# The first expert's turned rows: products with a 0/1 matrix instead of the slot buffers

**Profile.** One profiled execution on the slowest core, in us unless ns is written; L12 is line 12 of the kernel. 1 busy time (PEld: TensorE's weight loads), 2 busy tenths in 40 slices (PEclk: granted clock), 3 DMA queues, 4 the chain that ended last, 5 costly groups with the idle time before them and its releaser, 6 DMA issues.

```text
span 1797.9 us, 20581 instructions
## 1 busy us (share of the span) xinstructions
PE 1581.0 (88%) x7316; PEld 1108.9 (62%) x7316; DVE 1054.4 (59%) x1687; ACT 829.1 (46%) x1255; POOL 141.5 (8%) x123
## 2 busy tenths in 40 slices
PE   6999778789999965999999499887999949999995
PEld 3885445346666743777776288544588736777763
DVE  4205786467230454999996421776521169999982
ACT  3412334246120453878775442343410257787762
POOL 0440000120000001000000144002000010000000
PEclk8999889899999987999999699998999979999996
DMA  9941554795021426999999213254202758999952
GB/s 384 301 162 36 187 186 167 259 327 185 3 94 58 176 106 248 376 401 389 406 383 344 102 48 109 94 196 183 94 1 97 293 221 342 390 406 389 403 207 79
DMA packets 92493, 396.85 MB, mean 221 GB/s; under 512 B 5452, under 2 KB 10374, under 8 KB 80134
## 3 DMA queue, kind: packets, MB, share of 16 engines
q1 hardware_dynamic: 78880, 345.46, 50.7%
q0 software_dynamic: 9664, 37.75, 6.4%
q10 hardware_dynamic: 3878, 12.68, 2.2%
HBM read 338.20 MB, written 57.67 MB: 220 GB/s over the span
## 4 chain that ended last, share of the span: by engine, by line
PE 77%; DVE 9%; DMA 7%; issue 3%; ACT 3%; POOL 1%; ACTq 0%; POOLq 0%; DVEq 0%; SPq 0%
PE banks L726 14%; PE banks L718 10%; PE banks L1091 6%; PE banks L1092 6%; PE banks L1093 6%; PE banks L1122 3%; PE banks L1123 3%; PE banks L1124 3%; DMA W<-in_w_mod 3%; PE banks L656 2%; PE banks L955 2%; PE banks L683 2%; DMA W<-in_w_in 2%; PE banks L811 2%; PE banks L936 1%
## 5 line engine op out<-in xcount | busy, mean ns | idle before, releaser
L1091 PE MATMUL banks<-W_r,arena_r 128*96 128x512 f32 x384 | 156.4, 407 | 3.4 <-ACT arena_r L1451 3.4
L2046 DVE TENSOR_TENSOR W_r<-W,H_r 128x1024 fp32r<-128x1024 f32 x128 | 148.2, 1221 | 3.3 <-ACT OL_r L1441 1.7
L1441 ACT ACTIVATE H_r<-W 128x1024 fp32r<-128x1024 f32 x128 | 124.9, 1054 | 0.5 <-issue 0.3
L1932 DVE TENSOR_TENSOR arena<-banks,arena 128x512 f32<-128x512 f32 (+1 forms) x32 | 17.8, 558 | 170.0 <-ACT arena L1394 170.0
L1394 ACT ACTIVATE arena<-banks 128x512 f32<-128x512 f32 (+1 forms) x32 | 15.7, 491 | 194.2 <-PE banks L726 113.7
L1092 PE MATMUL banks<-H_r,arena_r 128*96 128x512 f32 x256 | 103.7, 405 | 0.0
L1093 PE MATMUL banks<-H_r,arena_r 128*96 128x512 f32 x256 | 103.4, 404 | 0.0
L1123 PE MATMUL banks<-arena_r,OL_r 128*96 128x512 f32 x256 | 101.5, 396 | 0.0
L1124 PE MATMUL banks<-arena_r,OL_r 128*96 128x512 f32 x256 | 101.1, 395 | 0.0
L1092 PE MATMUL banks<-OL_r,arena_r 128*96 128x512 f32 x256 | 100.9, 394 | 0.0
L1093 PE MATMUL banks<-OL_r,arena_r 128*96 128x512 f32 x256 | 100.4, 392 | 0.0
(11 more groups left out here) (327 smaller groups left out, 3793.3 us busy)
## 6 DMA issues: line engine op xcount, KB each, us to landing
W<-in_w_gate_e SPq DMA_DIRECT2D x32, 2048.0 KB, 11.6
W<-in_w_mod SPq DMA_DIRECT2D x24, 2048.0 KB, 7.9
W<-in_w_in SPq DMA_DIRECT2D x18, 2048.0 KB, 12.6
W<-in_w_up_e SPq DMA_DIRECT2D x16, 2048.0 KB, 10.6
W<-in_w_down_e SPq DMA_DIRECT2D x16, 2048.0 KB, 10.4
VG<-in_w_up_e SPq DMA_DIRECT2D x16, 2048.0 KB, 10.8
arena<-in_w_down_e SPq DMA_DIRECT2D x16, 2048.0 KB, 10.2
slots_out<-rope_sb POOLq DMA_DIRECT2D x4, 6144.0 KB, 66.8
```

The lines of the kernel that those rows point to most:

```text
L1091: mm(o, xsT_hi[p][:, k, :], lo[:, k, :], start=(k == 0), stop=False)
L1441: fn(w_hi[name][:, c], w_raw[name][p][:, c], ACT.Copy).then_inc(S("w_hi", l), 1)
L2046: vv.tensor_tensor(w_lo[name][p][:, w], w_raw[name][p][:, w], w_hi[name][:, w].bitcast(F32), ALU.subtract) \
```

**Timings so far.**

- median of 3 runs (lowest, highest): 1799.26 us (1789.08, 1804.26)
- the profiled execution: its own time, its span: 1800.02 us, 1797.9 us
- mean granted TensorE clock: 0.938 of full
- PE busy: 1581.0 us (88%)
- DVE busy: 1054.4 us (59%)
- ACT busy: 829.1 us (46%)
- POOL busy: 141.5 us (8%)
- moved by DMA: 396.85 MB, mean 221 GB/s

**Computes.**

```python
def moe_ffn(h, w_router, router_bias, w_gate, w_up, w_down):
    scores = sigmoid(h @ w_router)
    ...                                   # experts (n, 2): best group of 4, then its 2 best experts
    wts = take_along_axis(scores, experts, axis=1); wts = wts / sum(wts, axis=-1, keepdims=True)
    ...                                   # dest: a row of buf for every (token, expert), sorted by expert
    buf = zeros((n_blocks * MOE_BLOCK, d)).at[dest].set(h[tok_s])
    yb = (silu(xb @ w_gate[e]) * (xb @ w_up[e])) @ w_down[e]      # for every block xb of expert e
    y = yb.reshape(-1, d)[dest] * w_s[:, None]
    return zeros_like(h).at[tok_s].add(y)
```

**Patch.** Expert 0's turned rows are made by TensorE from `htok` itself: for each of 8 pieces of 128 features, the tokens' piece (as the stationary operand) times `in_slot`, which holds a 1 where a token sits in a slot of expert 0, is summed over the token tiles, 4 in layer 0 and 2 in layer 1, straight into the two banks where the transposes of `turn_slots` went. VectorE makes `in_slot` by one comparison a tile. All rows are still scattered, as other experts need them; the load of expert 0's rows falls away. The turn of expert 1's rows moves on TensorE from ahead of the first up product to its middle. ScalarE rounds the turned rows ahead of the first up weights, and VectorE follows it.

```diff
+        in_slot = piece(9984, TILES * CAP).rearrange("p (t s) -> p t s", t=TILES)
...
 (SyncE)
+                sp.wait_ge(*at("slots_taken", l, 1))
                 sp.wait_ge(*at("slots_landed", l, 16))
                 load_weights("down", 0, 1)
...
 (TensorE)
+                for ll, name, value in last_turns[l][2:4]:
+                    pe.wait_ge(*at(name, ll, value))
+                pe.wait_ge(*at("in_slot", l, 1))
+                pe.wait_ge(*at("htok", l, 2 * n))
+                for k in range(KD):
+                    for t in range(n):
+                        x = mm(banks[:, 2 + k // 4, k % 4 * CAP:(k % 4 + 1) * CAP], htok[:, t, k * P:(k + 1) * P], in_slot[:, t, :],
+                               start=(t == 0), stop=(t == n - 1))
+                x.then_inc(S("slots_taken", l), 1)
+
                 for ll, name, value in last_turns[l]:
                     pe.wait_ge(*at(name, ll, value))
-                pe.wait_ge(*at("htok", l, 2 * n))
...
-                def turn_slots(j, p, first=False):
+                def turn_slots(j, p):
                     i = j * 2 + p
-                    pe.wait_ge(*at("slots_landed", l, 16 * i + 16))
-                    if not first:
-                        pe.wait_ge(*at("xh", l, 2 * i))
-                        pe.wait_ge(*at("xl", l, 2 * i))
+                    pe.wait_ge(*at("slots_landed", l, 16 * i))
+                    pe.wait_ge(*at("xh", l, 2 * i))
+                    pe.wait_ge(*at("xl", l, 2 * i))
...
-                turn_slots(0, 0, True)
                 take_in(0, 0, "gate", 0, True)
                 take_in(0, 0, "gate", 1, True)
+                take_in(0, 0, "up", 0, True)
                 turn_slots(0, 1)
-                take_in(0, 0, "up", 0, True)
                 take_in(0, 0, "up", 1, True)
...
 (ScalarE)
                 round_weights("gate", 0, 0)
-                round_weights("up", 0, 0, range(UP_EARLY[l], CHUNKS))
                 act.wait_ge(*at("nb_ready", l, 1))
                 nb = act.value_load(nbi[0:1, 0:1], min_val=0, max_val=ROUNDS_OF_SLOTS - 1) + 1
+                round_turned(0, 0)
+                round_weights("up", 0, 0, range(UP_EARLY[l], CHUNKS))
                 act.wait_ge(*at("slots_sent", l, 16 * 2 * n))
-                load_slots(0, 0)
-                round_turned(0, 0)
                 load_slots(0, 1)
...
 (VectorE)
                 vv.tensor_copy(pick_row[:, 1, 0:n], raw[1]).then_inc(S("picked", l), 1)
+                for t in range(n):
+                    x = vv.tensor_scalar(in_slot[:, t, :], slot_no[:, 0:CAP], R(11)[:, t, 0:1], R(0)[:, t, 0:1], ALU.is_equal, ALU.mult)
+                x.then_inc(S("in_slot", l), 1)
...
                 rest("gate", 0, 0, early=UP_EARLY[l])
+                rest_turned(0, 0)
                 rest("up", 0, 0, range(UP_EARLY[l], CHUNKS))
-                rest_turned(0, 0)
                 silu(0, 0)
```

More of the change, by code:

```diff
@@ L99 @@
     a_ready=4, q_rot=10, q_rope=8, k_ready=8, v2_ready=4, neg_max=32, p_exp=32, p_norm=32, pT_ready=32, m_ready=32,
-    mix_sig=16, mix_a=8, mix_b=8, mixed=8, z_mixed=8, score=1, scored=1, htok=8, taken=1, nb_ready=1, z_ready=8,
+    mix_sig=16, mix_a=8, mix_b=8, mixed=8, z_mixed=8, score=1, scored=1, in_slot=1, htok=8, taken=1, nb_ready=1, z_ready=8,
     picked=1, slots_sent=128, y_all_stored=16, y_picked0=32, y_picked1=32, y_weighed=4, y_summed=4, y_turned=2,
```

**Effect.** Run time went down by 0.86%.

| | before | after |
|---|---|---|
| median of 12 runs each (lowest, highest) | 1798.93 us (1789.08, 1805.45) | 1782.51 us (1777.11, 1788.1) |
| ratio, 95% interval | | 0.9914, 0.9898 to 0.9931 |
| profiled execution: time, span | 1800.02 us, 1797.9 us | 1786.02 us, 1783.9 us |
| mean granted TensorE clock | 0.938 | 0.945 |

The changed kernel is 16.4 us (0.9%) faster. The two traces differ by 14.0 us, inside the interval of the ratio (12.4 to 18.3 us).

What follows compares the result with a forecast made beforehand. The prediction took TensorE to pace the loop, its start released by the second expert's turn; 10.5 and 8 us sooner, less a little given back by DMA, gave 12 to 19, most likely 17: 1782 us, range 1773 to 1793.

Steps and rivals of the forecast that it cites:

- The main cause: Each expert stage: TensorE idles from routing known (669.4, 1447.4 us) until expert 0's rows return (689.7 in layer 0); products avoid this.
- The way to the end: Loop paced by TensorE, busy 269.65 of 272 us: a shift of its start should reach the kernel's end, once per layer.
- What the moved turn costs: Second expert's turn waits for the gate product and half the up product: 5.6 + 2.8 us, at 0.23 a product.
- The size of the products: 0/1 products, 0.20 us an instruction at low clock, 0.10 at full: 9 to 10 us in layer 0, 5.5 in layer 1.
- The start of the products: Routing known at 669.4 and 1447.4 us; after the products, expert 0's turned rows ready near 680 and 1453.5 us.
- The pause ahead of the gate product: From turned rows near 680 and 1453.5 us to the first gate product near 681 and 1456 us.
- The warm clock: First gate product, near 681 and 1456 us, finds a warm clock; the gate product takes 5.6 us, 0.23 a product.
- The sum: Second expert's turn moves from 700.63 to about 690 and 1472.31 to about 1464.5: 10.5 and 8 us; together most likely 17.
- case of half clock throughout: If the 0/1 products stay at half clock, 13 and 6.5 us long, the gain is 6 and 6 us.
- The rival with instructions of twice the price: 96-column instructions cost 0.4 us at half clock: products last 25 and 13 us, kernel about 1804 us.

**Why the prediction was right, and where its steps missed.**

**The main cause.** The prediction said that in each expert stage TensorE stands idle until the first expert's rows have gone to the slot buffers in HBM and come back, and that making the turned rows by products fills this time. That is what gives the result. With the new order of work alone and the rows still by way of HBM, the kernel took 1805.0 us (1.0028 of the kernel before); with the products it takes 1782.5 us (0.9914). In the traces of these two kernels, counted from the first running-count product of the routing, the first gate product starts after 26.6 us by way of HBM and after 17.8 us with the products in layer 0, and after 19.5 and 12.3 us in layer 1: 16.0 us less for both. From the gate product to the turn of the second expert's rows it is another 0.9 and 2.2 us less, since less of it runs at half clock. To the last store of each stage it is 20.8 us, beside the 22 us of the medians.

**The way to the end.** The prediction let only the turn of the second expert's rows set the start of the loop, since ScalarE and VectorE begin the next weights' rounding behind it. Right: putting that turn back ahead of the first up product, and nothing else, gave 1775.6 us (0.9867). In the timelines the turn came 2.8 and 1.75 us sooner in the two layers, and the stages ended 3.4 and 0.6 us sooner. Nor did the loop take the gain back, as it might have with DMA 98% busy in it: 7.4 and 7.0 us at the turn were 6.6 and 7.5 us at the last store.

**What the moved turn costs.** The prediction counted the 2.8 us of half an up product that now stand ahead of this turn, but put nothing for what follows from it. With only the new order the kernel became 5 to 6 us slower. The turn comes 2.4 us later in each layer; and as half a product that used to stand behind the turn now stands ahead of it, TensorE idles for 5.4 us instead of 3.4 ahead of the first hidden rows and then needs 5.8 and 5.7 us instead of 4.9 for the stretch up to the loop's next turn, more of it at half clock.

**The size of the products.** The forecast was 9 to 10 us for the 64 instructions of layer 0; they took 9.96. For the 32 of layer 1 it was 5.5, with about 4 us at half clock and the rest at full; they took 7.1, 0.22 us each, at a granted clock of 0.51, so hardly any of them at full clock. This made the turned rows of layer 1 1.6 us late.

**The start of the products.** The forecast let them begin as soon as the 0/1 matrices stood, and had the turned rows ready near 680 us. In layer 0 they began 2.5 us after the routing's last cast had ended, and the rows were ready at 683.3 us, 1.7 us later than forecast when the later start of the stage (1.65 us) is taken off. They write two accumulation banks, and in layer 0 one of these held the running counts, which was declared free only when the number of slot rounds had been worked out. With that bank freed at its last read, the products began 1.0 us sooner in the one run made.

**The pause ahead of the gate product.** The forecast put 1 us in layer 0 and 2.5 us in layer 1 between the turned rows and the gate product. The kernel before had idled 1.69 us there in both layers, and the changed kernel did for 1.68: 0.7 us more than forecast in layer 0, 0.8 less in layer 1.

**The warm clock: this step failed.** The prediction said that the first gate product "finds a warm clock". In layer 0 it found it for less than 1 us: TensorE paused for 1.65 us while the turned rows were split, and from about 685.7 to 688.8 us the granted clock was 0.50 (1.2 GHz), its products 0.43 us apart instead of 0.23. That costs 1.5 us. In layer 1, behind a pause of the same length, it did find it. Filled with products of constants, the pause left the clock at 1.00 (2.4 GHz), and the turn came 1.2 us nearer; but this is one run, and with the pause left in, part of the gate product ran at half clock in four of six stages, so what makes the clock fall stays open. The page "TensorE: Matmul & The Clock Gate" of the Trainium skill, section "What's actually happening", says that the throttled level is the default and that activity releases it; the traces agree: in layer 0 the granted clock was 0.50 in the first 4.7 us of the 0/1 products and 0.93 in the rest, and in the kernel before it was 0.50 in the first 4.35 us of the gate product.

**The sum.** Forecast at the turn were 10.5 and 8 us; there were 7.4 and 7.0. Of the 3.2 us missing in layer 0, 1.7 are the later rows, 0.7 the pause, and the rest the half clock in the gate product, whose 1.5 us are partly covered by 0.6 us that the forecast had rounded up. In layer 1 the rows were 1.8 us late and the pause 0.8 us shorter than forecast. The prediction's own terms add up to 18.5 us, and 17 was forecast because DMA could give a little back in the loop; it gave none back. Its case of half clock throughout, 6 and 6 us, comes to about 7 and 7 by its own prices. The traces bear out 14 of the 17 us; that the medians differ by 16.4 is within what they leave uncertain (12.4 to 18.3). So the time forecast, 1782 us, lay on the measured 1782.5 partly by luck. The rival with instructions of twice the price, 0.4 us, did not come: they took 0.16 us each in layer 0 and 0.22 in layer 1.

**What the clock alone gives.** The kernel before, with TensorE kept busy by idle products during its wait and nothing else changed, took 1792.9 us (0.9971, 0.9952 to 0.9989), though the clock then stayed up through the gate product only in layer 0. So a clock that is up at the start of the stage is a real but smaller part: with both gate products and both first turns at full clock the turn of the second expert's rows would come about 5 us sooner over the two layers, an estimate from the trace of the kernel before (ten and nine instructions at 0.43 us instead of 0.23, and turns of 1.54 us instead of 0.82).

**What to carry to other kernels.**

When an engine waits for data that goes out to HBM only to be sorted, look whether the first piece can be made from what still lies on the chip by an engine that idles: the rest can take the long way behind it. Then find which single event releases the steady loop, and put it as early as its own data allow; here the move of one turn behind half a product gave back 5 to 7 us of the about 22 that the products had won, and without that move the kernel took 1775.6 us. Price a filler or a product at half clock until a trace shows otherwise, and look at what else still holds the buffers that it writes.

**What the runs showed of the hardware that was not expected.**

- A pause of 1.68 us was followed by half clock 0.75 us after TensorE had started again, though 10 us of dense products stood before it. After a pause of the same length in layer 1 of the same run the clock stayed at full, and in the kernel with the turn put back it fell in both layers. Where the level falls is not settled by the length of the pause alone. The page "TensorE: Matmul & The Clock Gate" of the Trainium skill, section "What's actually happening", has the number of slow products after a start vary from run to run; these traces show such a spread behind a pause too, between none and about 3 us of half clock.
- In layer 1 the 32 instructions of the 0/1 products took 7.12, 6.39, 6.21 and 5.61 us in four kernels in which these products were the same, at mean granted clocks of 0.51, 0.57, 0.59 and 0.66.
- Products of 128 by 128 weights with 96 columns in plain float32 took 0.16 us an instruction on the mean of a stretch at a granted clock of 0.73, and 0.22 us at 0.51.
